# Splitting the recurrent unit of a hybrid encoder layer into two coroutines with four scratch sets

## The chip, the cores and the metric

The kernel runs as one program on the 8 cores of one Trainium2 chip. Every core works on one prompt stream of 8192 frames and on two short decode streams of 16 frames; nothing is exchanged between cores. The metric is the device time of the slowest core in microseconds (us).

## The reference, cut to what matters

One layer: `h = rms_norm(x)`, then one projection into u, q, k, v and two gates. Branch A is a causal depthwise convolution of width 4 on u and then a gated linear recurrence (RG-LRU) along time. Branch B is a windowed attention with RMS-normed q and k. The branches are gated, summed, projected and added to x; then comes a convolutional FFN. The part that the change touches is branch A:

```python
u, new_rnn_conv = causal_dwconv(u, rnn_conv_prev, w, b)          # 4 taps
r = sigmoid(u_blk @ w_a + b_a); i = sigmoid(u_blk @ w_x + b_x)   # 8 blocks of 128
log_a = -8 * r * softplus(-lam); a = exp(log_a)
b = sqrt(-expm1(2 * log_a)) * (i * u)
h_t = a_t * h_(t-1) + b_t                                        # scan along time
q = rms_norm(q per head) ; k = rms_norm(k per head)              # 8 + 2 heads of 128
```

## The kernel before, in words

A core first converts all weights to bf16 in a DRAM scratch (`wsc`), some 540 us. Then it walks over 16 tiles of 512 frames (W = 512) and one tile of 32 frames with both decode streams. Feature blocks of 128 lie on the partitions, frames along the free dimension. A tile has these stages: `front_gen` (norm, transposes, then branch A, the q, k and v projections), `mid` (attention, gates and both projections, output projection, second norm), `ffn_up`, and `wdown_gen`, which is written out together with the `front_gen` of the next tile.

The order is decided in Python and is fixed. Every `P.add(engine, ...)` appends one instruction to that engine's stream; an engine runs its stream strictly in order, and waits are put in from the tiles that each instruction reads and writes. Coroutines mix the streams: `par` (L545) makes one turn after another, and in each turn it advances each of its coroutines to its next `yield`, in the order of the list. So "turn 7" below means what the seventh (counted from 0) turn of the inner `par` of the front (L753) appends.

In the kernel before this inner `par` has three chains. Two lanes run `rnn_unit(n)` (L601) for n = 0, 2, 4, 6 and n = 1, 3, 5, 7; the third runs ten q and k heads, `qk_unit` (L668, called Q0 to Q9 here), and four v units (L722, V0 to V3). An `rnn_unit` takes 16 turns:

- 0: eight matmuls of u (L483 into bank U of the lane); 1: the four taps (`conv_taps`: ACT L523, then six DVE instructions L531 and L534 and one L537); 2: POOL cast to bf16 (L617); 3: gate A matmul (L619); 4: ACT exp (L622); 5: gate X matmul (L625); 6: ACT exp (L628).
- 7: two ACT Ln (L632); 8: two ACT Exp (L636); 9: ACT exp for `a` (L639) and POOL product (L641); 10: POOL square (L644); 11: ACT Ln (L647); 12: ACT Exp (L650); 13: DVE product (L652); 14: DVE scan (L657, L660); 15: POOL cast into `yr` (L663).

A lane has one scratch set: four buffers of `tl` (acc, t1, t2, ta) and one of `tlb`. A `qk_unit` takes six turns: eight matmuls into bank psB0 (L483), ACT square (L686), a ones matmul (L688), ACT Ln (L691), ACT Exp (L694), and the DVE product (L697, L702 for k) that frees psB0. All ten heads and the four v units (two turns each) use that one bank, so each waits for the one before. The chain of Q and V has 10 x 6 + 4 x 2 = 68 turns, a lane 4 x 16 = 64. The PE stream goes on to the attention of `mid` (first matmul L779) only when V3 is through.

The store of the tile's result (L931, on POOL's queue) is appended after the front; the load of the next input (L906, on SP's queue) waits for a store to land, and the weights of `mid` (L474) stand behind it on SP's queue. `tmpf` and `tmpb` (L317, L322) hand out buffers of the same `tl` and `tlb` in turn to `mid` and `ffn_up`.

Of the kernel before, what the change touches and what calls it, by code (L numbers as in the profile page):

```python
# [7 lines left out]
F32 = mybir.dt.float32  # L8
BF16 = mybir.dt.bfloat16
# [179 lines left out]
D = 1024  # L189
# [34 lines left out]
def build_program(T, n_cores_hint=8):  # L224
# [35 lines left out]
    P = Prog(nc)  # L260
# [4 lines left out]
    xn = P.sbuf("xn", [128, 2, D], BF16)  # L265
    hTa = P.sbuf("hTa", [128, 8, 512], BF16)
    hTb = P.sbuf("hTb", [128, 8, 512], BF16)
    tl = P.sbuf("tl", [128, 15, 512], F32)
    tlb = P.sbuf("tlb", [128, 6, 512], BF16)
    yr = P.sbuf("yr", [128, 8, 512], BF16)  # L270
    ya = P.sbuf("ya", [128, 8, 512], BF16)
# [5 lines left out]
    vc = P.sbuf("vc", [128, 2, 2, 128], BF16)  # L277
    btab = P.sbuf("btab", [128, 2, 8, 128], BF16)
    pT = P.sbuf("pT", [128, 4, 512], BF16)
    yat = P.sbuf("yat", [128, 2, D], BF16)  # L280
    actb = P.sbuf("actb", [128, NFB, 512], BF16)
    ring = P.sbuf("ring", [128, NRING, 2048], BF16)
    prm = P.sbuf("prm_s", [128, NPRM], F32)
# [31 lines left out]
        return psB[i], ("psB", i)  # L315

    def tmpf():  # L317
        i = cnt["tf"] % 15
        cnt["tf"] += 1
        return tl[:, i, :], ("tl", i)  # L320

# [219 lines left out]
    def chain(gens):  # L541
        for g in gens:
            yield from g
# [36 lines left out]
    def front_gen(ti, xs_i, W, rows, nsub, segs, first_tile, is_sample):  # L580
# [17 lines left out]
            if slot_uses[sid] == 0:  # L598
                release(slot_cache[sid])

        def rnn_unit(n, lane):  # L601
            bU, bUk = banks8[2 * lane]
            bG, bGk = banks8[2 * lane + 1]
            acc, acck = tl[:, 4 * lane + 0, :], ("tl", 4 * lane + 0)
            t1, t1k = tl[:, 4 * lane + 1, :], ("tl", 4 * lane + 1)
            t2, t2k = tl[:, 4 * lane + 2, :], ("tl", 4 * lane + 2)
            ta, tak = tl[:, 4 * lane + 3, :], ("tl", 4 * lane + 3)
            ucb, ucbk = tlb[:, lane, :], ("tlb", lane)
            wv, wkey = use_slot(SL_U + n // 2)
            mm_fm(bU[:, 0:W], bUk, wv, wkey, (n % 2) * 128, hTa, HT, W)  # L610
            done_slot(SL_U + n // 2)
            yield
            conv_taps(bU, bUk, acc, acck, W, segs, 4, lambda j, n=n: prmc(P_CW + j * 8 + n, 1), prmc(P_CB + n, 1),
                      lambda sidx, n=n: st[:, ST_HU + sidx * 24 + n * 3:ST_HU + sidx * 24 + n * 3 + 3],
                      lambda sidx, n=n: ("st_hu", sidx, n))
            yield
            P.add("pool", lambda e: e.tensor_copy(out=ucb[:, 0:W], in_=acc[:, 0:W]), reads=[acck], writes=[ucbk])  # L617
            yield
            P.add("pe", lambda e: e.matmul(bG[:, 0:W], lhsT=gwa[:, n, :], rhs=ucb[:, 0:W], start=True, stop=True),  # L619
                  reads=["gwa", ucbk], writes=[bGk])  # L620
            yield
            P.add("act", lambda e: e.activation(out=t1[:, 0:W], in_=bG[:, 0:W], func=AF.Exp, scale=-1.0,  # L622
                                                bias=dv[:, DV_NBA + n:DV_NBA + n + 1]), reads=[bGk] + CONSTS, writes=[t1k])
            yield
            P.add("pe", lambda e: e.matmul(bG[:, 0:W], lhsT=gwx[:, n, :], rhs=ucb[:, 0:W], start=True, stop=True),  # L625
                  reads=["gwx", ucbk], writes=[bGk])
            yield
            P.add("act", lambda e: e.activation(out=t2[:, 0:W], in_=bG[:, 0:W], func=AF.Exp, scale=-1.0,  # L628
                                                bias=dv[:, DV_NBX + n:DV_NBX + n + 1]), reads=[bGk] + CONSTS, writes=[t2k])
            yield  # L630
            for tt, ttk in ((t1, t1k), (t2, t2k)):
                P.add("act", lambda e, tt=tt: e.activation(out=tt[:, 0:W], in_=tt[:, 0:W], func=AF.Ln, bias=1.0),  # L632
                      reads=[ttk], writes=[ttk])
# [12 lines left out]
            yield
            P.add("act", lambda e: e.activation(out=t1[:, 0:W], in_=t1[:, 0:W], func=AF.Ln, bias=1.0, scale=-1.0),  # L647
                  reads=[t1k], writes=[t1k])
            yield
            P.add("act", lambda e: e.activation(out=t1[:, 0:W], in_=t1[:, 0:W], func=AF.Exp, scale=0.5), reads=[t1k], writes=[t1k])  # L650
            yield
            P.add("dve", lambda e: e.tensor_tensor(out=t2[:, 0:W], in0=t2[:, 0:W], in1=t1[:, 0:W], op=ALU.mult),  # L652
                  reads=[t1k, t2k], writes=[t2k])
            yield
            for (c0, L, sidx) in segs:
                hcol = st[:, ST_H + sidx * 8 + n:ST_H + sidx * 8 + n + 1]
                P.add("dve", lambda e, c0=c0, L=L, hcol=hcol: e.tensor_tensor_scan(  # L657
                    out=acc[:, c0:c0 + L], data0=ta[:, c0:c0 + L], data1=t2[:, c0:c0 + L], initial=hcol,
                    op0=ALU.mult, op1=ALU.add), reads=[tak, t2k, ("st_h", sidx, n)], writes=[acck])
                P.add("dve", lambda e, c0=c0, L=L, hcol=hcol: e.tensor_copy(out=hcol, in_=acc[:, c0 + L - 1:c0 + L]),  # L660
                      reads=[acck], writes=[("st_h", sidx, n)])
            yield
            P.add("pool", lambda e: e.tensor_copy(out=yr[:, n, 0:W], in_=acc[:, 0:W]), reads=[acck], writes=[("yr", n)])  # L663
            yield

        qk_cnt = {"i": 0}

        def qk_unit(hb):  # L668
            i = qk_cnt["i"]
            qk_cnt["i"] += 1  # L670
            qps, qpk = banks8[6]
            sps, spk = banks8[7]
            sq, sqk = tlb[:, 3 + i % 2, :], ("tlb", 3 + i % 2)
            lt, ltk = tl[:, 12 + i % 2, :], ("tl", 12 + i % 2)
            if hb < 8:
                sid = SL_Q + hb // 2
                wv, wkey = use_slot(sid)
# [18 lines left out]
            if hb < 8:  # L696
                P.add("dve", lambda e: e.scalar_tensor_tensor(  # L697
                    out=qT[:, hb, 0:W], in0=qps[:, 0:W], scalar=dv[:, DV_GQS:DV_GQS + 1], in1=lt[:, 0:W],
                    op0=ALU.mult, op1=ALU.mult), reads=[qpk, ltk] + CONSTS, writes=[("qT", hb)])
            else:  # L700
                g = hb - 8
                P.add("dve", lambda e: e.scalar_tensor_tensor(  # L702
                    out=kT[:, g, 128:128 + W], in0=qps[:, 0:W], scalar=prmc(P_GK, 1), in1=lt[:, 0:W],
                    op0=ALU.mult, op1=ALU.mult), reads=[qpk, ltk] + CONSTS, writes=[("kT", 1)])
                outs = []
                if is_sample:
                    for (c0, L, sidx) in segs:
                        outs.append((c0, L, kvs[0:L, sidx - 1, 0, g * 128:(g + 1) * 128], ("kvs", sidx - 1, 0)))
                elif ti == NT - 1:
                    outs.append((W - 128, 128, kvo[:, 0, g * 128:(g + 1) * 128], ("kvo", 0)))  # L710
                for (c0, L, dst, dkey) in outs:
                    kf, kfk = tl[:, 14, :], ("tl", 14)
                    P.add("dve", lambda e, c0=c0, L=L: e.scalar_tensor_tensor(
                        out=kf[:, 0:L], in0=qps[:, c0:c0 + L], scalar=prmc(P_GK, 1), in1=lt[:, c0:c0 + L],
                        op0=ALU.mult, op1=ALU.mult), reads=[qpk, ltk] + CONSTS, writes=[kfk])
                    P.add("pe", lambda e, L=L: e.transpose(sps[0:L, 0:128], kf[:, 0:L], identf[:, :]),
                          reads=[kfk, "identf"], writes=[spk])
                    P.add("act", lambda e, dst=dst, L=L: e.activation(out=dst, in_=sps[0:L, 0:128], func=AF.Copy),
                          reads=[spk], writes=[dkey])
# [30 lines left out]
        else:  # L750
            vjobs = [(sidx - 1, c0, L, vb[0:L, sidx, :, 0:128], ("vb", sidx), (kvs[0:L, sidx - 1, 1, :], ("kvs", sidx - 1, 1)))
                     for (c0, L, sidx) in segs]
        yield from par([chain([rnn_unit(n, 0) for n in (0, 2, 4, 6)]),  # L753
                        chain([rnn_unit(n, 1) for n in (1, 3, 5, 7)]),
                        chain([qk_unit(hb) for hb in range(10)] + [v_unit(jb) for jb in vjobs])])

    def mid(ti, xs_i, W, rows, nsub, segs, first_tile, is_sample):
# [14 lines left out]
        for (c0, nq, kbs) in ajobs:  # L772
# [19 lines left out]
            for h in range(8):  # L792
                g = h // 4
                lst = [pts[(g, kb)] for (kb, *_r) in kbs]
                for idx, (po, pk, vv, vk, nk) in enumerate(lst):
# [8 lines left out]
                  reads=[dpk] + CONSTS, writes=["smal"])  # L804
            P.add("dve", lambda e, nq=nq: e.reciprocal(out=smal[0:nq, 8:16], in_=smal[0:nq, 0:8]), reads=["smal"],
                  writes=["smal2"])
            yi = cnt["yat"] % 2
            cnt["yat"] += 1
            for half in range(2):
                P.add("dve", lambda e, half=half, yi=yi, nq=nq: e.tensor_tensor(  # L810
                    out=yat[0:nq, yi, half * 512:(half + 1) * 512].rearrange("p (h d) -> p h d", h=4),
# [222 lines left out]
```

How the kernel before makes its waits and increments, by code:

```python
        def emit(name, e, tail=False):  # L150
            for op in streams.get(name, []):
                for sem, val in op.waits:
                    e.wait_ge(sem, val)
                if op.fn is None:
                    continue
                ins = op.fn(e)
                if op.is_dma:
                    ins.then_inc(op.dsem.sem, 16)
                elif op.needs_sig:
                    ins.then_inc(eng_sems[name], 1)
            if tail:
                for sem, val in finals:
                    e.wait_ge(sem, val)
```

## Time and profile before

| | |
|---|---|
| time, median of 3 runs | 7087.96 us (6867.62 to 7133.13) |
| profiled execution, its time | 6864.14 us |
| its span, slowest core (core 1) | 6862.6 us (cores 6823.4 to 6862.6) |
| mean granted TensorE clock of core 1 | 0.855 |
| busy, core 1 | PE 68%, DVE 37%, ACT 37%, POOL 8% |

The profile is one execution, seen on core 1. PE is TensorE, PEld its weight loads, DVE is VectorE, ACT is ScalarE, POOL is GpSimd, SPq is SyncE's DMA queue. Matmul ends are modelled, so durations of the pipelined matmuls are best read from starts.

### The profile page before, as it was taken

What the parts mean: (1) busy time and instruction counts of PE and PEld (TensorE: products, weight loads), DVE (VectorE), ACT (ScalarE), POOL (GpSimd) and SP (SyncE); (2) the same over time, 40 slices, a digit from 0 to 9 for tenths busy, and PEclk for the clock granted to TensorE, in tenths of its full rate; (3) what the DMA queues carried; (4) which work ended last, traced back from release to release, by engine and by line L of the source; (5) the groups of instructions that cost most, each with busy time, mean ns of one, the idle gap of its engine ahead of it and who ended that gap; (6) DMA issues with size and microseconds to landing.
All of it is one profiled execution on the core that took longest, in us unless ns stands there. A gap on an engine that the chain in (4) does not pass through costs nothing.

```text
span 6862.6 us, 82901 instructions; the slowest of 8 cores (6823.4 to 6862.6 us)
## 1 busy us (share of the span) xinstructions
PE 4643.2 (68%) x25752; PEld 2412.6 (35%) x25752; DVE 2522.2 (37%) x5358; ACT 2557.8 (37%) x4313; POOL 569.1 (8%) x718
## 2 busy tenths in 40 slices
PE   0003877868686867778686868777686868687773
PEld 0001443435243434434252434334352434343342
DVE  1002342525343443424343433434243434334253
ACT  0004334343434344343434343443434343433421
POOL 0001000010101010000101010100001010100000
PEclk9997888979797978888897979888797979798885
DMA  6773222323132313223231313233231323132234
GB/s 168 193 201 99 92 86 105 114 80 124 70 118 77 122 65 123 96 105 108 76 126 65 128 60 130 77 111 108 89 120 71 121 79 118 58 133 86 93 126 167
DMA packets 263679, 736.03 MB, mean 107 GB/s; under 512 B 22960, under 2 KB 90224, under 8 KB 263248
## 3 DMA queue, kind: packets, MB, share of 16 engines
q1 hardware_dynamic: 254480, 696.59, 31.3%
q0 software_dynamic: 8768, 34.13, 1.4%
q8 instruction: 217, 3.56, 0.2%
q14 instruction: 214, 1.75, 0.1%
HBM read 663.47 MB, written 67.62 MB: 107 GB/s over the span
## 4 chain that ended last, share of the span: by engine, by line
PE 51%; DVE 17%; DMA 11%; issue 10%; ACT 9%; POOL 1%; DVEq 1%; ACTq 0%; SPq 0%; POOLq 0%
PE psA L483 25%; PE psC L565 12%; DVE tl L531 9%; DMA wsc<-yr 7%; PE psB L483 6%; DMA ring<-wsc 3%; DVE tl L534 3%; PE psB L729 2%; ACT tl L523 1%; DVE yat L810 1%; PE psA L779 1%; PE psA L782 1%; ACT tl L636 1%; PE psC L796 1%; PE psB L511 1%
## 5 line engine op out<-in xcount | busy, mean ns | idle before, releaser
L483 PE MATMUL psA<-hTb,ring 128*128 128x512 bf16 (+1 forms) x5984 | 1310.4, 374 | 134.5 <-DVE st L537 82.5
L531 DVE SCALAR_TENSOR_TENSOR tl<-psA,prm_s,tl 128x511 f32<-128x511 f32 (+4 forms) x1224 | 845.3, 691 | 448.7 <-ACT tl L523 303.3
L483 PE MATMUL psA<-hTa,ring 128*128 128x512 bf16 (+1 forms) x3264 | 797.6, 399 | 137.0 <-DMA ring<-wsc 132.0
L483 PEld LDWEIGHTS psA<-hTb,ring 128*128 128x128 bf16 x5984 | 549.1, 99 | 892.3 <-issue 317.3
L483 PE MATMUL psB<-hTa,ring 128*128 128x512 bf16 (+1 forms) x1360 | 518.8, 552 | 490.1 <-DVE qT L697 473.3
L565 PE MATMUL psC<-ring,actb 128*128 128x256 bf16 (+1 forms) x5720 | 679.5, 282 | 96.2 <-DVE actb L893 92.3
L565 PEld LDWEIGHTS psC<-ring,actb 128*128 128x128 bf16 (+1 forms) x5720 | 573.1, 101 | 191.3 <-issue 105.8
L891 ACT ACTIVATE tl<-tl 128x512 f32<-128x512 f32 (+1 forms) x374 | 226.5, 606 | 905.6 <-DVE tl L534 897.1
L511 PE MATMUL psB<-identb,xn 128*128 128x128 bf16 (+1 forms) x1040 | 103.4, 265 | 642.6 <-DVE xn L503 632.5
L483 PEld LDWEIGHTS psA<-hTa,ring 128*128 128x128 bf16 x3264 | 323.5, 105 | 581.9 <-issue 307.7
L523 ACT ACTIVATE tl<-psA,prm_s 128x512 f32<-128x512 f32 (+1 forms) x510 | 378.7, 743 | 303.9 <-PE psA L483 267.4
L483 PEld LDWEIGHTS psB<-hTa,ring 128*128 128x128 bf16 x1360 | 161.9, 129 | 786.5 <-issue 761.1
L572 DVE TENSOR_TENSOR xt<-psC,xt 128x256 f32<-128x256 f32 (+1 forms) x520 | 195.1, 418 | 609.7 <-PE psC L565 486.8
L862 DVE TENSOR_TENSOR tlb<-psA,tl 128x512 bf16<-128x512 f32 (+1 forms) x136 | 90.0, 662 | 817.7 <-PE psA L483 759.3
L893 DVE TENSOR_TENSOR actb<-psA,tl 128x512 bf16<-128x512 f32 (+1 forms) x374 | 247.7, 662 | 232.1 <-PE psA L483 118.9
L534 DVE SCALAR_TENSOR_TENSOR tl<-st,prm_s,tl 128x1 f32<-128x1 f32 (+2 forms) x1224 | 269.2, 220 | 133.1 <-DVE tl L531 7.3
L511 PEld LDWEIGHTS psB<-identb,xn 128*128 128x128 bf16 (+1 forms) x1040 | 86.4, 120 | 657.1 <-issue 655.7
L493 POOL TENSOR_SCALAR rs<-ss 128x4 f32<-128x4 f32 (+1 forms) x34 | 6.5, 192 | 3474.2 <-ACT sqs L489 3474.2
L697 DVE SCALAR_TENSOR_TENSOR qT<-psB,dv,tl 128x512 bf16<-128x512 f32 (+1 forms) x136 | 97.8, 719 | 470.4 <-ACT tl L694 470.1
L686 ACT ACTIVATE tlb<-psB 128x512 bf16<-128x512 f32 (+1 forms) x170 | 97.7, 575 | 428.4 <-PE psB L483 409.0
L565 PE MATMUL psC<-ring,mixed 128*128 128x256 bf16 (+1 forms) x2080 | 236.9, 277 | 29.9 <-DVE mixed L866 27.2
L848 ACT ACTIVATE tl<-psA,dv 128x512 f32<-128x512 f32 (+1 forms) x136 | 90.2, 663 | 417.8 <-PE psA L483 417.7
(120 smaller groups left out, 5423.3 us busy)
## 6 DMA issues: line engine op xcount, KB each, us to landing
ring<-wsc SPq DMA_DIRECT2D x1020, 512.0 KB, 4.3
xt<-xp SPq DMA_DIRECT2D x16, 2048.0 KB, 9.2
yp<-xt POOLq DMA_DIRECT2D x16, 2048.0 KB, 8.8
wsc<-yr SPq DMA_DIRECT2D x110, 256.0 KB, 3.6
ring<-wsc SPq DMA_DIRECT2D x68, 384.0 KB, 4.2
actb<-w_in SPq DMA_DIRECT2D x32, 512.0 KB, 5.0
actb<-w_up SPq DMA_DIRECT2D x32, 512.0 KB, 5.4
actb<-w_down SPq DMA_DIRECT2D x22, 512.0 KB, 5.3
```

The lines of the kernel that those rows point to most:

```text
L483: P.add("pe", lambda e, kc=kc: e.matmul(out_ap, lhsT=wv[:, kc, col0:col0 + 128], rhs=rhs_t[:, kc, 0:W], start=(kc == 0), stop=(kc == nk - 1)),
L511: P.add("pe", lambda e, kc=kc, r=r, bkb=bkb: e.transpose(bkb[:, kc * 128:kc * 128 + rows], xn[0:rows, r, kc * 128:(kc + 1) * 128], identb[ ...
L523: P.add("act", lambda e: e.activation(out=acc[:, 0:W], in_=ps[:, 0:W], func=AF.Identity, bias=bcol, scale=wcol_fn(ntap - 1)), reads=[pskey ...
L531: P.add("dve", lambda e, c0=c0, L=L, s=s, wj=wj: e.scalar_tensor_tensor(out=acc[:, c0 + s:c0 + L], in0=ps[:, c0:c0 + L - s], scalar=wj, in ...
L534: P.add("dve", lambda e, c0=c0, s=s, wj=wj, hal=hal: e.scalar_tensor_tensor(out=acc[:, c0:c0 + s], in0=hal[:, nh - s:nh], scalar=wj, in1=a ...
L565: P.add("pe", lambda e, j=j, kc=kc, wv=wv: e.matmul(psC[0:rows, j * 256:(j + 1) * 256], lhsT=lhs_t[:, kc, j * 128:j * 128 + rows], rhs=wv[ ...
L572: P.add("dve", lambda e, j=j, cg=cg: e.tensor_tensor(out=xt[0:rows, xs_i, j, cg * 256:(cg + 1) * 256], in0=psC[0:rows, j * 256:(j + 1) * 256],
L686: P.add("act", lambda e: e.activation(out=sq[:, 0:W], in_=qps[:, 0:W], func=AF.Square), reads=[qpk], writes=[sqk])
L697: P.add("dve", lambda e: e.scalar_tensor_tensor(out=qT[:, hb, 0:W], in0=qps[:, 0:W], scalar=dv[:, DV_GQS:DV_GQS + 1], in1=lt[:, 0:W], op0= ...
L729: P.add("pe", lambda e, kc=kc: e.matmul(vps[0:L, 0:256], lhsT=hTa[:, kc, c0:c0 + L], rhs=wv[:, kc, 0:256], start=(kc == 0), stop=(kc == 7) ...
L891: P.add("act", lambda e, gl=gl, acc=acc: e.activation(out=gl[:, 0:W], in_=acc[:, 0:W], func=AF.Gelu), reads=[acck], writes=[glk])
L893: P.add("dve", lambda e, kc2=kc2, gl=gl, bps=bps: e.tensor_tensor(out=actb[:, kc2, 0:W], in0=bps[:, 0:W], in1=gl[:, 0:W], op=ALU.mult), re ...
```

## The change

`rnn_unit` is cut behind turn 6 into `rnn_head(n)` (7 turns) and `rnn_tail(n)` (9 turns, Ln onward). The heads and the tails are four chains of their own in the inner `par`, in the order even heads, odd heads, even tails, odd tails, Q and V. A tail waits in Python until its head has been written out; head n waits until tail n-4 has. There are four scratch sets (n % 4); the two PSUM banks of a lane stay (n % 2). `tl` grows from 15 to 19 buffers, `yat`, the attention output before its transpose, shrinks from two buffers to one, and the Q units move to other buffers of `tl` and `tlb`. No instruction is added or removed.

```diff
-    tl = P.sbuf("tl", [128, 15, 512], F32)
+    tl = P.sbuf("tl", [128, 19, 512], F32)
...
-    yat = P.sbuf("yat", [128, 2, D], BF16)
+    yat = P.sbuf("yat", [128, 1, D], BF16)
...
-        i = cnt["tf"] % 15
+        i = cnt["tf"] % 19
...
-        def rnn_unit(n, lane):
+        done_head = {}
+        done_tail = {}
+
+        def rnn_head(n):
+            lane = n % 2
+            sset = n % 4
             bU, bUk = banks8[2 * lane]
             bG, bGk = banks8[2 * lane + 1]
-            acc, acck = tl[:, 4 * lane + 0, :], ("tl", 4 * lane + 0)
+            acc, acck = tl[:, 4 * sset + 0, :], ("tl", 4 * sset + 0)
...
-            ucb, ucbk = tlb[:, lane, :], ("tlb", lane)
+            ucb, ucbk = tlb[:, sset, :], ("tlb", sset)
+            while n >= 4 and not done_tail.get(n - 4):
+                yield
             wv, wkey = use_slot(SL_U + n // 2)
...
             yield
+            done_head[n] = True
+
+        def rnn_tail(n):
...
+            while not done_head.get(n):
+                yield
             for tt, ttk in ((t1, t1k), (t2, t2k)):
...
             yield
+            done_tail[n] = True
...
-            sq, sqk = tlb[:, 3 + i % 2, :], ("tlb", 3 + i % 2)
-            lt, ltk = tl[:, 12 + i % 2, :], ("tl", 12 + i % 2)
+            sq, sqk = tlb[:, 4 + i % 2, :], ("tlb", 4 + i % 2)
+            lt, ltk = tl[:, 16 + i % 2, :], ("tl", 16 + i % 2)
...
-        yield from par([chain([rnn_unit(n, 0) for n in (0, 2, 4, 6)]),
-                        chain([rnn_unit(n, 1) for n in (1, 3, 5, 7)]),
+        yield from par([chain([rnn_head(n) for n in (0, 2, 4, 6)]),
+                        chain([rnn_head(n) for n in (1, 3, 5, 7)]),
+                        chain([rnn_tail(n) for n in (0, 2, 4, 6)]),
+                        chain([rnn_tail(n) for n in (1, 3, 5, 7)]),
                         chain([qk_unit(hb) for hb in range(10)] + [v_unit(jb) for jb in vjobs])])
...
-            yi = cnt["yat"] % 2
-            cnt["yat"] += 1
+            yi = 0
```

## Rows read from the trace of the kernel before

**Rows 1.** The page: busy time, share of the span and instructions of PE

```profile
PE 4643.2 (68%) x25752; PEld 2412.6 (35%) x25752; DVE 2522.2 (37%) x5358; ACT 2557.8 (37%) x4313; POOL 569.1 (8%) x718
```

**Rows 2.** Windows, core 1, stages of one tile: busy us and count per engine, clock, DMA

```profile
947.00:1071.64 124.64, 67.56 (x227) 25.28 (x225) 50.46 (x94) 65.77 (x114) 28.55 (x33) 0.71 0.09 30
1071.64:1100.91 29.27, 18.94 (x195) 12.10 (x192) 7.01 (x16) 11.90 (x20) 0.98 (x3) 0.85 0.66 251
1100.91:1167.80 66.89, 58.71 (x259) 25.15 (x258) 14.47 (x24) 28.62 (x49) 0.00 (x0) 0.96 0.29 103
...
1324.80:1450.50 125.70, 68.29 (x226) 26.06 (x224) 50.46 (x94) 65.88 (x114) 28.54 (x33) 0.69 0.09 33
```

**Rows 3.** Timeline of PE in one front: start, us, line, tiles, count, idle before

```profile
947.01 3.62 PE L483 MATMUL psA<-hTa,ring 128*128 128x512 bf16 x16
...
960.58 3.57 PE L483 MATMUL psB<-hTa,ring 128*128 128x512 bf16 x8 [0.79 <-DVE qT L697]
...
975.30 5.60 PE L483 MATMUL psA<-hTa,ring 128*128 128x512 bf16 x16
...
1033.55 3.57 PE L483 MATMUL psB<-hTa,ring 128*128 128x512 bf16 x8 [6.58 <-DVE qT L697]
...
1054.64 3.44 PE L483 MATMUL psB<-hTa,ring 128*128 128x512 bf16 x8 [0.79 <-DVE kT L702]
...
1064.41 1.87 PE L729 MATMUL psB<-ring,hTa 128*128 128x256 bf16 x8 [5.11 <-DVE kT L702]
...
1071.64 0.38 PE L779 MATMUL psA<-qT,kT 128*128 128x512 bf16 x1
```

**Rows 4.** Waits in that front, 947 to 1071.6: us in total, times, longest

```profile
PE psB L483 <- DVE qT L697: 29.9, 7, 7.2
```

**Rows 5.** Source view of L523, whole run: idle ACT before it until (us, times)

```profile
  POOL yr L663: 6.8, 7
...
  DVE tl L657: 2.5, 2
```

**Rows 6.** Timeline of all engines, turns 7 to 18 of that front

```profile
960.61 2.19 ACT L632 ACTIVATE tl<-tl 128x512 f32<-128x512 f32 x4
...
966.02 2.49 POOL L641 TENSOR_TENSOR tl<-tl 128x512 f32<-128x512 f32 x2 [8.27 <-ACT tl L636]
...
968.47 2.04 POOL L644 TENSOR_TENSOR tl<-tl 128x512 f32<-128x512 f32 x2
...
972.13 1.29 DVE L652 TENSOR_TENSOR tl<-tl 128x512 f32<-128x512 f32 x2 [1.87 <-ACT tl L650]
...
976.54 0.15 DVE L660 COPY st<-tl 128x1 f32<-128x1 f32 x1
...
979.02 0.78 ACT L523 ACTIVATE tl<-psA,prm_s 128x512 f32<-128x512 f32 x1 [2.10 <-PE psA L483]
979.90 0.75 DVE L531 SCALAR_TENSOR_TENSOR tl<-psA,prm_s,tl 128x511 f32<-128x511 f32 x1 [3.20 <-PE psA L483]
...
987.21 0.74 DVE L697 SCALAR_TENSOR_TENSOR qT<-psB,dv,tl 128x512 bf16<-128x512 f32 x1
987.22 0.61 POOL L617 CAST tlb<-tl 128x512 bf16<-128x512 f32 x1 [3.15 <-DVE tl L534]
```

**Rows 7.** Timeline of ACT and PE, one Q unit behind its projection at 1033.55

```profile
1037.21 0.60 ACT L686 ACTIVATE tlb<-psB 128x512 bf16<-128x512 f32 x1 [0.86 <-PE psB L483]
...
1037.96 0.38 PE L688 MATMUL psB<-tlb,onesb 128*128 128x512 bf16 x1 [0.84 <-ACT tlb L686]
...
1038.75 0.59 ACT L691 ACTIVATE tl<-psB 128x512 f32<-128x512 f32 x1
...
1039.72 0.63 ACT L694 ACTIVATE tl<-tl 128x512 f32<-128x512 f32 x1 [0.38 <-ACT tl L691]
```

**Rows 8.** Timeline: store, next load, first gate matmuls of `mid`

```profile
1070.81 1.02 POOL L931 DMA_DIRECT2D yp<-xt  x1
...
1100.91 5.94 PE L483 MATMUL psA<-hTa,ring 128*128 128x512 bf16 x16
```

More of the change, by code:

```diff
@@ L599, in done_slot @@
                 release(slot_cache[sid])
-        def rnn_unit(n, lane):
+        done_head = {}
[3 more added lines that the diff above has]
+            sset = n % 4
             bU, bUk = banks8[2 * lane]
             bG, bGk = banks8[2 * lane + 1]
-            acc, acck = tl[:, 4 * lane + 0, :], ("tl", 4 * lane + 0)
-            t1, t1k = tl[:, 4 * lane + 1, :], ("tl", 4 * lane + 1)
-            t2, t2k = tl[:, 4 * lane + 2, :], ("tl", 4 * lane + 2)
-            ta, tak = tl[:, 4 * lane + 3, :], ("tl", 4 * lane + 3)
-            ucb, ucbk = tlb[:, lane, :], ("tlb", lane)
+            acc, acck = tl[:, 4 * sset + 0, :], ("tl", 4 * sset + 0)
+            t1, t1k = tl[:, 4 * sset + 1, :], ("tl", 4 * sset + 1)
+            t2, t2k = tl[:, 4 * sset + 2, :], ("tl", 4 * sset + 2)
+            ta, tak = tl[:, 4 * sset + 3, :], ("tl", 4 * sset + 3)
+            ucb, ucbk = tlb[:, sset, :], ("tlb", sset)
+            while n >= 4 and not done_tail.get(n - 4):
+                yield
             wv, wkey = use_slot(SL_U + n // 2)
@@ L630, in rnn_unit @@
             yield
+            done_head[n] = True
+        def rnn_tail(n):
+            lane = n % 2
+            sset = n % 4
+            bU, bUk = banks8[2 * lane]
+            bG, bGk = banks8[2 * lane + 1]
+            acc, acck = tl[:, 4 * sset + 0, :], ("tl", 4 * sset + 0)
+            t1, t1k = tl[:, 4 * sset + 1, :], ("tl", 4 * sset + 1)
+            t2, t2k = tl[:, 4 * sset + 2, :], ("tl", 4 * sset + 2)
+            ta, tak = tl[:, 4 * sset + 3, :], ("tl", 4 * sset + 3)
+            ucb, ucbk = tlb[:, sset, :], ("tlb", sset)
+            while not done_head.get(n):
+                yield
             for tt, ttk in ((t1, t1k), (t2, t2k)):
@@ L711, in qk_unit @@
                 for (c0, L, dst, dkey) in outs:
-                    kf, kfk = tl[:, 14, :], ("tl", 14)
+                    kf, kfk = tl[:, 18, :], ("tl", 18)
                     P.add("dve", lambda e, c0=c0, L=L: e.scalar_tensor_tensor(
```

## The prediction

> **What bounds the kernel now.** I read the page first. PE is busy 68% of the span, no other engine half of it [rows 1], so no engine is simply full and the stages have to be looked at apart. The windows of one tile do that. From the first matmul of u to the first matmul of attention the front lasts 124.6 us, and in the next tile 125.7 [rows 2]. In it PE is busy 67.6, ACT 65.8, DVE 50.5, POOL 28.6 us, at a granted clock of 0.71; the gate stage of `mid` runs at 0.96 with PE nearly full. So the front is a latency chain of a third of the time (16 x 125 = 2000 of 6863 us), and the only stage the change rewrites. What ends it is V3, because PE goes through its stream in order and attention comes behind V3. V3 hangs on the chain of ten Q units in bank psB0: PE waited 29.9 us in this front for the DVE product that frees it [rows 4]. In time after 947.0: Q1's projection starts at 13.6, Q9's at 107.6, V0 at 117.4, attention at 124.6 [rows 3]. The two chains are level in turns: 68 for Q and V, 64 for a lane.
>
> **What the change does to the order.** I wrote out the turns. Before, turns 0 to 63 hold a pair of recurrent units in each 16, and Q advances one step in each. After, the heads H0/H1 are in turns 0 to 6; H2/H3 in 7 to 13 with T0/T1 in 7 to 15; H4/H5 in 17 to 23 with T2/T3 in 16 to 24; H6/H7 in 26 to 32 with T4/T5 in 25 to 33; T6/T7 in 34 to 42. Q and V still take turns 0 to 67, one step each: Q1 is projected in turn 6, Q7 in turn 42, V0 in turn 60. So the recurrence is finished 21 turns earlier, but nothing reads `yr` until after attention; the Q chain has the same 68 steps, and more foreign work per turn stands between them on ACT, DVE and PE until turn 42, none after. The sum is thus: (Q1 to Q7, crowded) + (Q7 to V0, alone) + (V0 to attention).
>
> **Crowded part, walked through with durations of before.** Prices: a u pair 3.6 us at full clock, 5.6 mixed; a Q projection 3.6 [rows 3]; four Ln 2.2, and I take four Exp as the same; two POOL products 2.5, two squares 2.0; product and scans of a pair 4.4 (972.1 to 976.5); the taps of a pair 7.3 on DVE (979.9 to 987.2), each head's cast behind its own [rows 6]. Times are again after the first u matmul.
>
> - Turns 7 to 16. PE: Q1 13.6 to 17.2, H2 and H3 to 20.8. ACT: T0/T1 Ln to 15.9, then it must do both tap starts (turn 8 puts them ahead of the tails' Exp), so Exp ends at 23.8. DVE: taps 19.9 to 27.3. POOL: the two head casts stand ahead of the tails' products in turn 9, so those can't begin before 27.9, where before they began at 19.0 [rows 6]; squares to 32.4. ACT: Ln, Exp, the head's Exp to 35.5. Scans to 38.1, against 29.5 before. Q2's square waits for ACT until 35.5; T2 Ln to 39.8; Q2's Exp 40.4.
> - Turns 17 to 25. PE has H4/H5 at 41.4. ACT: Exp of T2/T3 to 42.6, tap starts to 44.2. Q3 projection 41.4 to 44.9. DVE taps 43.5 to 50.9. POOL: products are done at 44.2, but the squares stand behind the cast of H5, 51.6 to 53.6. ACT stands idle from 46.1 to 52.7 for them; then Ln, gate A Exp, Exp to 56.8, gate X Exp to 59.6. Scans to 60.8, Q3's product to 61.6, Q4 projection 61.7 to 65.2.
> - Turns 26 to 33. ACT's order has Q4's square (65.3) ahead of T4's Exp and the taps: taps 69.0 to 76.4, Q4's product 77.2, Q5 projection 77.8 to 81.3, scans to 86.4.
> - Turns 34 to 42. T6/T7 alone with Q: Q5's product 88.4, Q6 from 88.6, Q7's projection at 100.1.
>
> Q1 to Q7 thus takes 86.5 us. Before it takes 72.9 (Q7's projection starts at 86.5, 1033.55) [rows 3]. The work in it is more (eight tails and six heads instead of about five and a half of each), so this is a shift and not all a loss.
>
> **Lonely part.** One Q unit by itself: projection to square 3.66, square to ones 0.75, to Ln 0.79, to Exp 0.97, Exp 0.63, then the product 0.75 and two hand-overs of about 0.1 to 0.15: 7.8 us [rows 3, 7]. Before, Q7 to V0 takes 30.9, 10.3 each; alone three take 23.4. V0 to attention takes 7.2 [rows 3], and I leave it. Front after: 100.1 + 23.4 + 7.2 = 130.7 us, against 124.6: 6.1 us more per tile, 98 us for 16 tiles.
>
> **The rest of the edit.** Scratch: two more sets could save only the waits for scratch. ACT waited ahead of the taps' start for the POOL cast of `yr` 6.8 us and for the scan 2.5 us, in the whole run [rows 5]: 9 us is all. (The Trainium skill, Perfetto Trace Analysis, section Optimization Strategy, says that the same gap repeating can mean too few buffers. It speaks for the change; its result is the second rival below.) The single `yat`: its next writer needs attention matmuls that stand behind the transposes on PE, so the wait is already met; 0, and without that cover at most a transpose, 0.6 us x 64 = 40. The ring of 19 instead of 15 buffers: `ffn_up` is held by four banks and never reaches round; 0. Weight loads of the front keep their number and are wanted earlier by one turn pair at most; DMA is 9% busy there [rows 2]; 0. On POOL's queue the store stands behind the last `yr` cast and now goes some 24 us earlier, and with it, on SP's queue, the next load and the weights of `mid`. Before, the store goes at 1070.8, and the first gate matmuls at 1100.9 had no wait [rows 8]: it is covered already, a gain of 0. Nobody gains from the earlier `yr` for the same reason.
>
> Sum: 6864 + 98 = 6962 us, 1.4% over the profiled execution. The median of the shown runs, 7088, lies above that execution and the lowest, 6868, beside it; I forecast against the latter. A measurement here tells about 2% from no change.
>
> **The rivals.**
> - *The overlap pays (not slower).* The point is Q7's projection: below 94.0 us after the start the front is shorter. If Q1 to Q7 keeps its 72.9 us, Q7 starts at 86.5, the front is 117.1, and the kernel gains 7.5 x 16 = 120 us: 6744. For it: ACT idles 59 us of the front, and the new order gives it work to fill them. Against: in-order streams put the tail's POOL and ACT steps behind the head's taps, 7.3 us each round. 0.14.
> - *Scratch was what bound it.* Then ACT could be kept full: 124.6 - 65.8 = 58.8 us off a front at most, 5920. The 9 us of rows 5 speak against it. With the smaller versions of it, 0.03.
> - *Nothing moves.* The engines run ahead in both orders and the Q chain is the same length; front within 2 us, 6864. 0.15.
> - *The clock.* The front gives PE the same columns in a longer time. A u pair took 3.62 us where PE had been at work and 5.60 behind an idle stretch (0.71 granted on average, 1.2 and 2.4 GHz mixed) [rows 2, 3]. If the three later pairs and their gates come at 1.2 GHz throughout, each costs some 3 us more than in the walk: front 140, +15, 7108. (The Trainium skill, TensorE: Matmul & The Clock Gate, Part 1, says that the throttled clock is the default and activity releases it; by it a denser head part could also win a u pair's 2 us back each time, 6 us a front, which would cancel my sum.) 0.15.
> - *Every crowded round is as bad as turns 17 to 25.* Some 24.8 us for nine turns at Q's pace (36.9 to 61.7): 36 turns take 99 from 13.6, Q7 at 113, front 143: 7160. 0.05.
> - The forecast itself, front 127 to 135, 6895 to 7030: 0.48.
>
> **How the numbers follow.** The likeliest is 6962. The range takes in the nothing case and the rival on the faster side to its own price, 6740, and the clock case with some 2 us a front more, 7140; outside remain half of the former, the tail of the latter and the rare ones, 0.19. Faster by over 2% (under 6727) needs more than the 120 us: 0.1. Slower by over 2% (over 7001, front over 133): the clock case, the bad rounds, and a third of the forecast's own band, 0.36. Within: 0.54.
>
> **What the profile after would show.** The front's window: 127 to 135 us, and `mid`, FFN and W-down as before. Q7's projection near 100 us, the last scan near 99, some 24 us before it was, and behind it only Q and V, at 7.8 us a unit. The store some 24 us earlier with no gain to PE. POOL's product or square directly behind a head's cast, and ACT waiting for L644 for several us before L647. I am wrong if Q7 starts before 94, if a lonely unit takes much less than 7.8 (a full clock), or if other stages move.

## The result and the profile after

The changed kernel is slightly slower. The ratio of its times to those of before is 1.0039, with a 95% interval of 1.0022 to 1.0057, some 27 us. The profiled execution took 6885.82 us against 6864.14. I had forecast 98 us, with the sign right and the size off by more than a factor of three. Runs in which one die had a lower clock are left out here and below; where an experiment had too few others, it has no ratio, and I read its stages on a core whose clock was not lowered.

The page of the kernel after, busy time of PE, is that of before [rows 1]; the windows, from the slowest core (core 3), show the front and then attention of one tile (us, busy us and count of PE, PEld, DVE, ACT, POOL, clock, DMA share, GB/s):

```profile
PE 4611.3 (67%) x25752; PEld 2408.5 (35%) x25752; DVE 2525.9 (37%) x5358; ACT 2550.7 (37%) x4313; POOL 568.1 (8%) x718
```

```profile
931.65:1059.97 128.32, 67.17 (x226) 25.54 (x224) 50.69 (x94) 65.44 (x114) 28.68 (x33) 0.69 0.23 82
1059.97:1089.30 29.33, 18.97 (x195) 12.09 (x193) 7.02 (x16) 11.93 (x20) 0.80 (x2) 0.85 0.06 19
```

The front has the same work and is 128.3 us long; its DMA share has risen from 0.09 to 0.23 and attention's has fallen from 0.66 to 0.06, because the store and the loads behind it moved forward [rows 2]. Attention takes 29.3 us as before: nobody was waiting for those transfers. To compare all tiles I took from the timeline of core 1, in both traces, the first u matmul, the first attention matmul and the first gate matmul of each tile from the second to the sixteenth:

| mean of 15 tiles, core 1 | before | after |
|---|---|---|
| front (first u to attention) | 126.0 (122.4 to 128.4) | 128.4 (125.7 to 130.4) |
| attention | 29.6 | 29.6 |
| front of the 32-frame tile | 86.4 | 92.1 |

So a full front costs 2.4 us more, and the small one 5.7: about 16 x 2.4 + 6 = 44 us in the fronts. The other stages give back some of it (gates 67.55 to 67.56, output projection 26.64 to 26.44, FFN up 89.83 to 89.71, down 38.49 to 38.33 us a tile), about 0.5 us a tile, 8 us. That leaves 36, inside the interval of the runs.

The mean of all eight cores is the better measure. From a tile's first u matmul to the next tile's, called the whole tile here, it is 380.0 us before and 381.7 after: front and attention 2.8 us more, the rest about 1.1 less. 1.7 x 16 = 27 us is what the runs show. The span of one core is a poor measure of so little, since its first u matmul comes at 512 to 565 us in the one trace and at 519 to 548 in the other, depending on the core.

The timeline of PE in that front, core 3:

```profile
931.65 3.62 PE L483 MATMUL psA<-hTa,ring 128*128 128x512 bf16 x16
...
945.57 3.57 PE L483 MATMUL psB<-hTa,ring 128*128 128x512 bf16 x8 [0.78 <-DVE qT L719]
948.93 4.42 PE L483 MATMUL psA<-hTa,ring 128*128 128x512 bf16 x16
962.52 2.72 PE L483 MATMUL psB<-hTa,ring 128*128 128x512 bf16 x8
968.84 6.39 PE L483 MATMUL psA<-hTa,ring 128*128 128x512 bf16 x16
975.06 1.89 PE L483 MATMUL psB<-hTa,ring 128*128 128x512 bf16 x8
993.26 3.57 PE L483 MATMUL psB<-hTa,ring 128*128 128x512 bf16 x8 [5.55 <-DVE qT L719]
996.63 4.46 PE L483 MATMUL psA<-hTa,ring 128*128 128x512 bf16 x16
1008.96 3.39 PE L483 MATMUL psB<-hTa,ring 128*128 128x512 bf16 x8
1019.25 3.34 PE L483 MATMUL psB<-hTa,ring 128*128 128x512 bf16 x8 [4.89 <-DVE qT L719]
1030.56 3.57 PE L483 MATMUL psB<-hTa,ring 128*128 128x512 bf16 x8 [6.76 <-DVE qT L719]
1038.08 3.57 PE L483 MATMUL psB<-hTa,ring 128*128 128x512 bf16 x8 [2.52 <-DVE qT L719]
1045.54 3.57 PE L483 MATMUL psB<-hTa,ring 128*128 128x512 bf16 x8 [2.47 <-DVE kT L724]
1052.85 1.80 PE L751 MATMUL psB<-ring,hTa 128*128 128x256 bf16 x8 [2.52 <-DVE kT L724]
...
1059.97 0.38 PE L803 MATMUL psA<-qT,kT 128*128 128x512 bf16 x1
```

The psB lines are Q1 to Q9. Counted from 931.65, Q1 starts at 13.9, Q3 at 43.4, Q4 at 61.6, Q5 at 77.3, Q6 at 87.6, Q7 at 98.9, V0 at 121.2, attention at 128.3. The four u pairs now start at 0, 17.3, 37.2 and 65.0; before, the last one started at 91.2. The recurrence is early and of no use: this is where its last scan ends, with Q7 not yet begun and the store leaving behind the last cast (timeline of DVE, POOL):

```profile
1027.74 1.65 DVE L678 TENSOR_TENSOR_SCAN tl<-tl,st 128x512 f32<-128x512 f32 x1
1029.49 0.15 DVE L681 COPY st<-tl 128x1 f32<-128x1 f32 x1
1029.52 0.61 POOL L684 CAST yr<-tl 128x512 bf16<-128x512 f32 x1 [1.21 <-DVE tl L678]
...
1030.10 1.02 POOL L954 DMA_DIRECT2D yp<-xt  x1
```

And this is turns 18 to 21, the place that the walk named (timeline of POOL and ACT):

```profile
973.57 2.50 POOL L662 TENSOR_TENSOR tl<-tl 128x512 f32<-128x512 f32 x2 [2.26 <-ACT tl L657]
...
976.11 1.32 ACT L660 ACTIVATE tl<-tl,dv 128x512 f32<-128x512 f32 x2
...
979.08 0.61 POOL L624 CAST tlb<-tl 128x512 bf16<-128x512 f32 x1 [3.02 <-DVE st L537]
...
982.49 0.61 POOL L624 CAST tlb<-tl 128x512 bf16<-128x512 f32 x1 [2.80 <-DVE tl L534]
983.07 2.04 POOL L665 TENSOR_TENSOR tl<-tl 128x512 f32<-128x512 f32 x2
...
984.20 0.63 ACT L668 ACTIVATE tl<-tl 128x512 f32<-128x512 f32 x1 [6.28 <-POOL tl L665]
```

POOL is through with the tails' products at 976.1, and the squares start at 983.07, directly behind the second head's cast, though ACT had written their input by 977.4. ACT stands idle 6.28 us for them; I had written 6.6.

### The profile page after: what moved, and what is told of

Same layout as the page of the kernel before. It is cut to its first block, busy times and chain, and to the rows that moved or that the text cites. A ratio compares the mean times of both kernels' runs of the same rounds, so it can differ in the third digit from the quotient of the medians.

```text
span 6884.3 us, 82752 instructions; the slowest of 8 cores (6852.4 to 6884.3 us)
## 1 busy us (share of the span) xinstructions
PE 4611.3 (67%) x25752; PEld 2408.5 (35%) x25752; DVE 2525.9 (37%) x5358; ACT 2550.7 (37%) x4313; POOL 568.1 (8%) x718
## 4 chain that ended last, share of the span: by engine, by line
PE 51%; DVE 17%; DMA 11%; issue 9%; ACT 9%; POOL 2%; DVEq 1%; ACTq 0%; SPq 0%; POOLq 0%
PE psA L483 25%; PE psC L565 12%; DVE tl L531 8%; DMA wsc<-yr 7%; PE psB L483 6%; DMA ring<-wsc 3%; DVE tl L534 3%; ACT tl L523 2%; PE psB L751 1%; DVE yat L833 1%; DVE tl L678 1%; PE psA L803 1%; PE psA L806 1%; PE psC L820 1%; POOL tl L665 1%
## 5 line engine op out<-in xcount | busy, mean ns | idle before, releaser
L523 ACT ACTIVATE tl<-psA,prm_s 128x512 f32<-128x512 f32 (+1 forms) x510 | 376.9, 742 | 221.5 <-PE psA L483 210.4
L626 PE MATMUL psA<-tlb,gwa 128*128 128x512 bf16 (+1 forms) x136 | 63.4, 469 | 394.1 <-POOL tlb L624 394.1
L565 PE MATMUL psC<-ring,mixed 128*128 128x256 bf16 (+1 forms) x2080 | 232.5, 274 | 29.1 <-DVE mixed L889 26.6
L483 PE MATMUL psA<-yr,ring 128*128 128x512 bf16 (+1 forms) x1088 | 245.2, 368 | 1.5 <-DVE tlb L885 1.5
```

Of the source, the lines that this page charges most:

```text
L483: P.add("pe", lambda e, kc=kc: e.matmul(out_ap, lhsT=wv[:, kc, col0:col0 + 128], rhs=rhs_t[:, kc, 0:W], start=(kc == 0), stop=(kc == nk - 1)),
L523: P.add("act", lambda e: e.activation(out=acc[:, 0:W], in_=ps[:, 0:W], func=AF.Identity, bias=bcol, scale=wcol_fn(ntap - 1)), reads=[pskey ...
L565: P.add("pe", lambda e, j=j, kc=kc, wv=wv: e.matmul(psC[0:rows, j * 256:(j + 1) * 256], lhsT=lhs_t[:, kc, j * 128:j * 128 + rows], rhs=wv[ ...
```

## The experiments

"Front plus attention" is from the same kind of reading, the mean of tiles 2 to 16 on one core: 155.6 before, 158.0 after. It differs by up to 1 us between the cores of one trace, so a smaller difference between two runs says nothing. Theory A: one chain of Q and V through one bank ends the front; the recurrence is finished early and its other steps only stand in that chain's way.

**Two pairs of banks for Q and V, with the kernel before and with the changed one.** The edit is the same in both:

```diff
-            i = qk_cnt["i"]
-            qk_cnt["i"] += 1
-            qps, qpk = banks8[6]
-            sps, spk = banks8[7]
+            i = hb % 2
+            qps, qpk = banks8[6 if i == 0 else 4]
+            sps, spk = banks8[7 if i == 0 else 5]
...
-            vps, vpk = banks8[6]
+            vps, vpk = banks8[6 if j % 2 == 0 else 4]
...
-                        chain([qk_unit(hb) for hb in range(10)] + [v_unit(jb) for jb in vjobs])])
+                        chain([qk_unit(hb) for hb in (0, 2, 4, 6, 8)] + [v_unit(jb) for jb in vjobs[0::2]]),
+                        chain([pause(20 if is_sample else 6)] + [qk_unit(hb) for hb in (1, 3, 5, 7, 9)] + [v_unit(jb) for jb in vjobs[1::2]])])
```

The pause keeps the second chain off the banks of `wdown_gen`, which it borrows. With the kernel before:

> The kernel before, with the ten Q heads and four V units on two chains with a pair of PSUM banks each (psB0/psB1 and psC0/psC1) in place of one chain. Theory A (the one chain of Q and V through psB0 ends the front; the recurrence is second): Q is done early, but the lanes of 64 turns keep the front at about 118 to 124 us (ACT's last step of U6/U7 comes at about 119 us and attention's exponentials stand behind it), so 0 to 2% faster than before. Rival B (the front is held by engine work or by order on ACT, POOL and DVE, whatever the number of Q chains): within 0.5% of before.

It had no ratio; its fastest run was 6854 us beside 6845 for the kernel before, but cores 0 to 3 of that run, one of which I read, ended at 6783 to 6800 us, against 6823 to 6844 in the other. The front fell to 111.4 us, further than the 118 to 124 that I expected, but attention rose to 41.5: 152.9 together, 2.7 us less than before. The whole tile takes 376.6 us on these four cores in place of 380.0, 0.9% less. PE reaches attention early, and then its exponentials (L790) wait on ACT behind the last pair's tail (L650) (timeline of PE and ACT, core 1):

```profile
1044.34 0.63 PE L781 MATMUL psA<-qT,kT 128*128 128x512 bf16 x1
...
1053.70 1.13 ACT L650 ACTIVATE tl<-tl 128x512 f32<-128x512 f32 x2
...
1054.74 2.04 ACT L790 ACTIVATE pT<-psA 128x512 bf16<-128x512 f32 x4
1055.46 0.26 PE L798 MATMUL psC<-vb,pT 128*128 128x128 bf16 x1 [7.26 <-ACT pT L790]
```

Theory A stands in direction, and the front alone is not the measure. It also shows that before the change the lanes were nearly as long as the Q chain.

With the changed kernel:

> The changed kernel with the same second pair of banks for Q and V. Theory A (the head/tail split does finish the recurrence some 20 us earlier and only the one Q chain hides that): ACT's last step of T6/T7 came at about 95 us of the walk, so the front falls from 128 to 97 to 108 us, 20 to 31 us less per tile, 4.5 to 7% faster than before. Rival B (order on the engines holds the front; more Q per turn makes each turn longer): front above 120 us, less than 1.5% from before.

Ratio 0.9386 (0.9366 to 0.9405). Front 97.3, attention 32.5, together 129.8: 28 us a tile less than the changed kernel. The windows of front and attention of one tile, and the waits in both (core 5; waiting engine and line, released by, us in total, times, longest):

```profile
905.93:1002.71 96.78, 56.95 (x226) 24.16 (x224) 45.98 (x88) 62.09 (x111) 26.19 (x30) 0.76 0.11 39
1002.71:1034.00 31.29, 19.59 (x185) 11.97 (x183) 11.16 (x22) 13.40 (x24) 3.25 (x6) 0.82 0.62 221
```

```profile
PE psA L626 <- POOL tlb L624: 22.8, 7, 4.4
...
ACT tl L668 <- POOL tl L665: 16.5, 8, 6.4
...
PE psB L483 <- DVE qT L722: 7.5, 3, 5.4
```

PE's wait for the Q product was 29.9 us before [rows 4] and is 7.5. The same second pair of banks brought 3.4 us a tile (0.9%) without the split and 28 us with it; the split brought a loss of 1.7 us a tile without the banks. The split pays only beside the second pair of banks, and most of what the banks bring comes only beside the split. Rival B falls.

**Tails ahead of heads in each turn**, with one Q chain and with two.

```diff
-        yield from par([chain([rnn_head(n) for n in (0, 2, 4, 6)]),
-                        chain([rnn_head(n) for n in (1, 3, 5, 7)]),
-                        chain([rnn_tail(n) for n in (0, 2, 4, 6)]),
+        yield from par([chain([rnn_tail(n) for n in (0, 2, 4, 6)]),
                         chain([rnn_tail(n) for n in (1, 3, 5, 7)]),
+                        chain([rnn_head(n) for n in (0, 2, 4, 6)]),
+                        chain([rnn_head(n) for n in (1, 3, 5, 7)]),
```

> The changed kernel with the two tail chains ahead of the two head chains in each turn, nothing else. Theory A with my walk (a tail's POOL product or square stands behind the casts of both heads, and its exponentials behind the starts of the taps): the tail's steps go up to 7 us earlier in each of three rounds, the scans end 5 to 15 us earlier, Q2 to Q6 are less delayed, front 118 to 125 us, 0.5 to 2% faster than the changed kernel, so level with before or 1.5% faster. Rival (only the count of turns matters, as Q is one chain): front stays at 127 to 129 us, 0.4% slower than before.

Ratio to before 0.9981 (0.9945 to 1.0017), 0.6% under the changed kernel's. Front 125.5, just over the 118 to 125 that I expected, attention 29.8, together 155.3. That is 2.7 us a tile less than the changed kernel, about the whole of the loss.

But the edit did not do what I had named. With the tail chains first, a tail is asked before its head has finished, and so it starts one turn later: T0 is in turns 8 to 16 in place of 7 to 15, T2 in 17 to 25 in place of 16 to 24. A turn later but ahead of the heads is the same place between them. In the second and the ninth tile of the two traces the instructions of heads and tails stand in the same order on PE, ACT, DVE and POOL. Only the steps of Q and V have moved, each ahead of the tails' steps that stood before it in its turn. The squares still stand directly behind the heads' casts (timeline of POOL, core 3, the place shown above for the changed kernel):

```profile
978.52 0.61 POOL L624 CAST tlb<-tl 128x512 bf16<-128x512 f32 x1 [3.02 <-DVE st L537]
981.95 0.61 POOL L624 CAST tlb<-tl 128x512 bf16<-128x512 f32 x1 [2.81 <-DVE tl L534]
982.52 2.04 POOL L665 TENSOR_TENSOR tl<-tl 128x512 f32<-128x512 f32 x2
```

Counted from the first u matmul, that last line is at 51.7 us, against 51.4 with the changed kernel, and the scans do not end 5 to 15 us earlier, as I had expected, but 0.7 later in this tile. Q7's projection starts at 95.5 us in the mean of 15 tiles on core 3, against 98.7. So the run shows what the tails' steps ahead of Q's cost, 2.7 us a tile, and nothing of what the heads' casts cost the tails.

> The changed kernel with two bank pairs for Q and V, and the tail chains ahead of the head chains. In the run with two banks ACT waited 16.5 us a tile for POOL's square, which stands behind the heads' casts. Theory A (with Q no longer last, the recurrence and the order on POOL and ACT end the front): the tails' steps come earlier now counts in full, front plus attention 129.8 falls to 120 to 126, ratio to before 0.915 to 0.93. Rival (the gain of tails first was Q's alone, 2.6 us a tile with one bank, 0.6%): ratio 0.930 to 0.94.

A miss. Its fastest run was 6433 us where the run with heads first had 6428; front plus attention 130.5, as the rival has it. ACT still waits for POOL's square, 16.7 us in front and attention of one tile (core 3):

```profile
PE psA L626 <- POOL tlb L624: 27.0, 7, 6.5
...
DVE tl L673 <- ACT tl L671: 23.1, 4, 8.4
...
ACT tl L668 <- POOL tl L665: 16.7, 8, 6.4
```

The wait could not shrink by this edit: as above, heads and tails keep their order on every engine, and the square stands behind the heads' casts as before. Whether those casts cost anything with two banks is untested, and what ends the front there is open.

**Q and V first in each turn**, with one chain and with two.

```diff
-        yield from par([chain([rnn_head(n) for n in (0, 2, 4, 6)]),
+        yield from par([chain([qk_unit(hb) for hb in range(10)] + [v_unit(jb) for jb in vjobs]),
+                        chain([rnn_head(n) for n in (0, 2, 4, 6)]),
```

> The changed kernel with the chain of Q and V first in each turn, ahead of heads and tails. Theory A (the one Q chain ends the front, and in the crowded turns it is delayed by what stands ahead of it on PE, ACT and DVE): each of Q2 to Q6 loses less to the u pairs (3.6 us) and to ACT work of its own turn; Q7's projection starts 5 to 12 us earlier than 98.9, front 117 to 124 us, 1 to 2.5% faster than the changed kernel, 0.5 to 2% faster than before. Rival (place within a turn does not matter, the tails' waits for POOL do): front 127 to 129 us, 0.4% slower than before.

No ratio; fastest run 6830 us, beside 6859. On core 5 the front was 124.0 and attention 30.3, 154.4 together, but W-down, up to the first u matmul, takes about 41.7 us a tile in place of 40.1, since Q0 now stands ahead of the u pair. The three together are 196.1 us, against 195.7 before and 198.1 with the changed kernel: 2 us or 0.5% of a tile won. Theory A has the direction; the front is at the upper end of its range, Q7's projection starts 4.7 us earlier (93.9 in the mean of 15 tiles) where I had 5 to 12, and the gain is under the 1 to 2.5% that I expected. Heads and tails keep their order here too.

> The changed kernel with two bank pairs for Q and V, and the two Q chains first in each turn. With one bank Q first took 3 to 4 us off front plus attention, since the Q chain was what ended it. Theory A (with two banks the Q chains are through at turn 40 or so and no longer end the front): putting them first gains nothing and holds the recurrence back: front plus attention 128 to 133, ratio 0.935 to 0.95. Rival (Q's place in the turn is worth the same 3.5 us with two banks): 126, ratio 0.93.

Ratio 0.9406 (0.9381 to 0.9431), front plus attention 130.1. As theory A says: with two chains Q's place in the turn is worth nothing, which fits a front that Q no longer ends.

**Q alone.** Branch A is left out of the front: `yr` is set to zero and the states of the convolution and of the recurrence are not computed.

> The kernel before with branch A left out of the front (yr is set to zero, its states are not computed), so that only Q and V stand there. Measures the Q chain by itself: a unit takes 7.3 to 7.5 us (Q7 to Q9 of the changed kernel took 7.5, 7.5 and 7.3), front 10 x 7.4 + 7 = 79 to 84 us, some 43 us a tile less, 6180 us. If PE kept its full clock there a unit would take under 6 us and the front 65; my prediction's own figure of 7.8 would give 85.

The timeline of PE in one front (core 1):

```profile
909.98 2.28 PE L483 MATMUL psB<-hTa,ring 128*128 128x512 bf16 x8
919.10 3.57 PE L483 MATMUL psB<-hTa,ring 128*128 128x512 bf16 x8 [3.69 <-DVE qT L696]
926.62 3.57 PE L483 MATMUL psB<-hTa,ring 128*128 128x512 bf16 x8 [2.53 <-DVE qT L696]
...
970.32 3.57 PE L483 MATMUL psB<-hTa,ring 128*128 128x512 bf16 x8 [2.52 <-DVE qT L696]
977.78 3.57 PE L483 MATMUL psB<-hTa,ring 128*128 128x512 bf16 x8 [2.47 <-DVE kT L701]
```

From 919.10 to 977.78 there are eight units: 7.3 us each, nearly all with their matmuls at 1.2 GHz (3.57 us for eight against 1.89). (The Trainium skill, TensorE: Matmul & The Clock Gate, Part 1, has the throttled clock as the default that activity releases; these rows agree: the eight matmuls that follow unbroken work took 2.28 us, those behind 2.5 to 3.7 us of idle PE 3.57.) The front, from 909.98 to attention's first matmul at 993.03, is 83 us, and 81.5 in the mean of 15 tiles. Cores 0 to 3 of the profiled execution took 6110 to 6152 us, where I had 6180. So the chain by itself is two thirds of the front; beside the recurrence it takes 126. This gives the least that one bank allows; it does not by itself say which chain ends the front of 126.

**The four sets without the split, and the side edits alone.** The first has `sset = n % 4` in an undivided `rnn_unit` on two lanes; both have 19 buffers and one `yat`.

> The kernel before with the four scratch sets and all side edits, and the recurrent unit still in one piece on two lanes. My step says that waits for scratch are 9 us in the whole run: 0 to 0.2% faster than before (ratio 0.998 to 1.000, or up to 1.002 with the side edits as measured). Rival (scratch was what bound the lanes): 2% or more faster.

No ratio; the two fastest runs took 6858 and 6864 us, beside 6859. Front 126.0 and attention 29.9, as before. Scratch bound nothing in two undivided lanes. Whether two sets would do with the split and two bank pairs was not run.

> The kernel before with only the side edits: 19 buffers in place of 15 for the rotating scratch, and one buffer for the attention output in place of two. My steps say both cost nothing: ratio 1.000 to before, 0.998 to 1.002. Rival (the single output buffer or the shifted rotation is what costs the 0.4%): 1.003 to 1.005.

Ratio 1.0020 (0.9994 to 1.0046). It doesn't exclude either 1.000 or the rival's lower end by itself; the run above, which contains the same edits, has the old front to a tenth, and so speaks for no cost.

**Two Q steps in each turn**, still one bank.

```diff
-                        chain([qk_unit(hb) for hb in range(10)] + [v_unit(jb) for jb in vjobs])])
+                        pace2(chain([qk_unit(hb) for hb in range(10)] + [v_unit(jb) for jb in vjobs]))])
```

(`pace2` yields after every second step.)

> The changed kernel, one Q bank, but the chain of Q and V takes two steps in each turn, so it is through in 34 turns instead of 68, beside the 43 of the recurrence. Theory A as first put (the number of turns that Q needs after turn 42 ends the front): Q's lonely part goes; the floor is the chain by itself, 10 x 7.4 + 7 = 81 us, and the last ACT step of the tails near 100: front 100 to 112, 2.5 to 6% faster than before. Variant B (the bank itself is the limit: with one bank the heavier turns only stretch all the others, as PE's stream stands behind each product): front 118 to 130 us, within 1.5% of before; then the second bank of the run with two banks was what counted.

The profiled execution took 6915 us, the fastest of its runs. Front 120.2, attention 41.4: 161.6 together, 3.6 us worse than the changed kernel. The timeline shows attention's exponentials (L817) standing behind the tails on ACT (PE and ACT, core 1):

```profile
1020.94 0.38 PE L808 MATMUL psA<-qT,kT 128*128 128x512 bf16 x1
...
1027.12 0.63 ACT L668 ACTIVATE tl<-tl 128x512 f32<-128x512 f32 x1 [1.46 <-POOL tl L665]
1028.12 0.63 ACT L668 ACTIVATE tl<-tl 128x512 f32<-128x512 f32 x1 [0.37 <-POOL tl L665]
...
1029.69 2.04 ACT L817 ACTIVATE pT<-psA 128x512 bf16<-128x512 f32 x4
```

Variant B holds. My first wording, that the turns behind turn 42 end the front, is wrong. PE's wait for the Q product did not shrink: 25.3 us in this front, 20.6 in that of the changed kernel on the same core. My reading is that with fewer turns for Q each turn waits for a Q unit in the one bank, and every stream waits with it.

**The split without overlap, and the old kernel with its phase shifted.**

```diff
-            while n >= 4 and not done_tail.get(n - 4):
+            while n >= 2 and not done_tail.get(n - 2):
```

> The changed kernel in all its parts (split, four sets, side edits), except that head n waits for tail n-2 in place of n-4, so that a pair's head starts only when the pair before is through: rounds of 17 turns, no two pairs side by side. Theory A (the small loss comes from the second pair's work standing between the steps of the one Q chain): front plus attention returns to 155 to 156.5 us, ratio to before 0.998 to 1.002. Rival (the loss comes from what is left of the edit, the split or the buffers): 157.5 to 159, ratio 1.003 to 1.006.

Ratio 1.0020 (0.9985 to 1.0056), which decides nothing; but front 129.8 and attention 29.1, 158.9 together, is not what theory A said. Without any overlap this order is as long as the changed kernel's. It is no clean undo, since a round has 17 turns, one more than before, and so other Q steps share their turns with other steps of the recurrence. The last pair now takes turns 51 to 66 in place of 48 to 63 and stands beside all of V: in the mean of 15 tiles Q1 to Q7 takes 67.0 us, less than before (72.8), but Q7 to V0 takes 38.4 (31.2) and V0 to attention 10.8 (8.4). Hence the last run:

```diff
-        yield from par([chain([rnn_unit(n, 0) for n in (0, 2, 4, 6)]),
-                        chain([rnn_unit(n, 1) for n in (1, 3, 5, 7)]),
+        yield from par([chain([pause(2)] + [rnn_unit(n, 0) for n in (0, 2, 4, 6)]),
+                        chain([pause(2)] + [rnn_unit(n, 1) for n in (1, 3, 5, 7)]),
```

> The kernel before, with the two lanes of the recurrence starting two turns later than the chain of Q and V; rounds of 16, two lanes, two scratch sets, no split. The run without overlap but with rounds of 17 turns had a front of 129.8 us, so the second pair side by side cannot be all that lengthens it. Theory C (what moves the front by a few us is the phase, which Q step shares a turn and an engine's stream with which step of the recurrence): front plus attention moves by 1.5 to 6 us from 155.6 in either direction, ratio off 1 by 0.3 to 1.5%. Theory A as first put (only deeper overlap lengthens the Q chain): front plus attention 155 to 156.5, ratio 0.998 to 1.002.

No ratio. I read tiles 2 to 13 of core 0, where the gates (67.8 us) and FFN up (89.8) are as they always are. There W-down up to the first u matmul takes 43.9 us against 40.1 (Q0 and its square go ahead of u now), the front 127.5, attention 30.8: 202.2 together against 195.7 before. That is 6.5 us a tile or 1.5%, and its fastest run, 6951 us beside 6843, says the same. Two turns of phase cost more than the whole change did, though 3.8 of the 6.5 us lie in W-down and only 2.7 in front plus attention. Theory C holds; the time is a little above its range.

## Why the prediction was right in sign and wrong in size

The step that failed is the size of the front's difference. The walk gave 6.1 us a tile; the traces show 2.4 on core 1, and all three terms came out lower than the walk had them:

| us, core 1 | forecast | mean of 15 tiles | forecast change | measured change |
|---|---|---|---|---|
| Q1 to Q7, crowded | 72.9 to 86.5 | 72.8 to 84.9 | +13.6 | +12.1 |
| Q7 to V0, lonely | 30.9 to 23.4 | 31.2 to 22.1 | -7.5 | -9.1 |
| V0 to attention | 7.2 to 7.2 | 8.4 to 7.7 | 0 | -0.7 |

Q1's own start adds 0.1. In words:

- **What ends the front.** Right for the changed kernel: there the run with two bank pairs takes 28 us off a tile. For the kernel before it is half right: the second pair of banks took 14.6 us off the front but 2.7 off front plus attention, since the lanes were nearly as long.
- **The order, turn by turn.** Right to about a microsecond from Q4 on. Walk and trace: Q4 61.7 and 61.6; Q5 77.8 and 77.3; Q6 88.6 and 87.6; Q7 100.1 and 98.9. ACT's stand for the squares 6.6 and 6.3. Q3 was 2 us off, 41.4 and 43.4: the u pair ahead of it took 6.39 us where the walk has 3.6. The rival of the clock had this in part: the three later pairs took 4.42, 6.39 and 4.46 us in the tile shown, 5.60, 3.62 and 3.61 in that of before, 2.4 us more in all and not some 3 each.
- **The yardstick.** I set the walk against the front of one tile, 124.6 us [rows 2]. The mean of 15 is 126.0. That alone is 1.4 of the 6.1 us, and 1.2 of it lies between V0 and attention. The other front of rows 2 had 125.7 and was a warning.
- **The lonely part.** The term of 23.4 us was too large. I built a unit of 7.8 us from one in which 0.97 us passed from the start of Ln to that of Exp, ACT idle for 0.38 of it (1038.75 to 1039.72) [rows 7]. In the changed kernel's Q7 it is 0.69 (1035.65 to 1036.34, core 3); why it was more before is not shown. After, Q7 to V0 took 22.3 us in the tile shown, and Q alone takes 7.3 a unit. 1.1 us.
- **The crowded part.** 86.5 us on the walk, 85.0 in the trace. Small beside the term, but the answer is a difference of two such terms: with the start of Q1 at 13.9, the net is 1.2 us. Together with the above: 6.1 - 1.4 - 1.1 - 1.2 = 2.4, the measured cost of a front.
- **The rest of the tile.** Taken as 0; it gave back about 0.5 us on core 1 and 1.1 in the mean of eight cores, for which no run shows a cause. The small tile, which I left out, cost 5.7 us by itself.
- **Scratch, `yat`, rotation, the store.** 0 each: the front of the run with the first three is 126.0. The store left 25 us earlier (98.5 us after the first u matmul, 123.8 before), near the 24 said, for nothing.
- **The reason.** It stands in the main. I put the loss down to foreign work standing between the Q chain's steps. Taking only the tails' steps from ahead of Q's, with all heads and tails in their old order, gives back 2.7 us a tile, the whole loss. What fell is the thought that only a second pair side by side can do this: an order without overlap is as long, and two turns of phase cost more than the change. The walk of the exact order gave the sign here; a count of the work in the way would not have.
- **Signs of being wrong.** None came: Q7 did not start before 94, a lonely unit took 7.4 us, and the other stages hardly moved. They tested the mechanism and not the size.
- **Chances.** The best chance was on a front of 127 to 135 us, which is what came; the times that I drew from it, 6895 to 7030, just miss the 6891 that the ratio gives, and 6962 was far off. A front that is 2% longer in a third of the kernel should have been written as within noise, with 20 to 60 us as its size.

## What to carry to other kernels

When two chains of about the same length run side by side, making one shorter gives little until the other is; here the one alone lost 0.4%, the other alone gained about 0.9% of a tile, and both together gained 6.1%. Before overlapping, look for the chain whose every link passes through one bank or buffer, multiply its links by the lonely length of one (here ten of 7.3 us, and V), and give it a second one. When coroutines wait for each other, write out the streams after an edit: a new place in the list need not be a new place in the stream. And when a forecast is a small difference of two large sums, take both from means over all tiles: one tile was 1% off, which was a quarter of the answer.

## What the runs showed that I had not expected

- The end of a front is not one time. With two bank pairs and no split PE reached attention 14.6 us earlier and attention took 11.9 us more, because ACT's stream still held the last pair of the lanes.
- Putting the tails ahead of the heads in the list left every head and tail where it was in the streams, and only moved Q. ACT's wait for the square, 16.5 us with heads first and 16.7 with tails first, was never put to the test.
- Shifting two lanes by two turns, with no other change, cost about 1.5%, read on one core and one pair of runs.
